# Decay to the chunk's end on ScalarE, and score blocks summed on VectorE ahead of the products with V

### Which function is being tuned?

```python
def chunk_gla(q, k, v, log_g):
    ...
    def step(state, inp):
        q_c, k_c, v_c, g_c = inp
        b = jnp.cumsum(g_c, axis=-2)
        o_inter = jnp.einsum('bhck,bhkv->bhcv', q_c * jnp.exp(b), state)
        diff = b[:, :, :, None, :] - b[:, :, None, :, :]
        decay = jnp.exp(jnp.where(mask, diff, 0.0)) * mask_f
        scores = jnp.einsum('bhtsk,bhsk->bhts', q_c[:, :, :, None, :] * decay, k_c)
        o = o_inter + jnp.einsum('bhts,bhsv->bhtv', scores, v_c)
        b_last = b[:, :, -1:, :]
        state = (jnp.exp(b_last[:, :, 0, :])[..., None] * state
                 + jnp.einsum('bhsk,bhsv->bhkv', k_c * jnp.exp(b_last - b), v_c))
        return state, o
    ...
def bidir_gla(q, k_f, k_b, v, g_f, g_b):
    ...
    return o[:bsz] + flip(o[bsz:])
```

### What was edited?

- The differences to the chunk's end, and the exponential after them, become eight short exponentials per unit on ScalarE, which take the chunk's total as their bias.
- The masks and the blocks are put in another order: the all-ones mask for the other tile's block comes first in the second group.
- VectorE sums the four blocks of the first group into one, in the free quarter of the second group's slot, and then this and the two further blocks of the tile's own into SUMS. TensorE multiplies two blocks per pair by V instead of five.
- For the first eight groups, whose two halves lie four groups apart and so in the same slot, the first sum is done in place in two steps.
- The sums of the second group follow its mask directly; the waits that set slots free are counted by pair.

```diff
--- before.py
+++ after.py
@@ -86,10 +86,13 @@
 
 
 assert len(PAIRS[0]) == 4
-TAKEN = [{0: (), 1: (), 2: (), 3: (0,), 4: (), 5: (4, 1), 6: (5, 2), 7: (6, 3), 8: ()}.get(g, (g - 2,))
-         for g in range(NGROUP)] + [(NGROUP - 2, NGROUP - 1)]
-TAKEN_AT = {g: n + 1 for n, g in enumerate(g for turn in TAKEN for g in turn)}
-SUMS = [PART_OF[:g + 1].count(0) for g in range(NGROUP)]
+
+
+PAIR_OF = [PART_OF[:g].count(PART_OF[g]) for g in range(NGROUP)]
+NPAIR = NGROUP // 2
+FIRST_OF = {g: g - (4 if g < 8 else 1) for g in range(NGROUP) if PART_OF[g] == 1}
+TAKEN = [tuple(x for x in (g - 2,) if x >= 0 and PART_OF[x] == 1) for g in range(NGROUP)]
+TAKEN += [tuple(x for x in (NGROUP - 2, NGROUP - 1) if PART_OF[x] == 1)]
 GROUP0 = [sum(GROUPS_OF[:u]) for u in range(6)]
 
 
@@ -102,7 +105,8 @@
     masks = [same(SUB) * (s <= t) / SUB_SCALE ** 2, same(SUB) * (s >= t) / SUB_SCALE ** 2]
     for m in LEVELS + (CHUNK,):
         masks.append(same(2 * m) * ((s // m) != (t // m)))
-    for n, m in enumerate(masks + [np.ones((P, P))]):
+    masks.insert(4, np.ones((P, P)))
+    for n, m in enumerate(masks):
         c[:, O_MASK + n * P:O_MASK + (n + 1) * P] = m
     c[:, O_ID:O_ID + P] = np.eye(P)
     c[:, O_IOTA:O_IOTA + P] = t
@@ -240,6 +244,7 @@
         RB = sb("RB", [P, T])
         WARM = sb("WARM", [P, 2])
         HST = sb("HST", [P, 4, 16])
+        SUMS = sb("SUMS", [P, 4, P])
         ZB = sb("ZB", [1, 512], BF16)
         RT = sb("RT", [P, 24, 16])
         IDX = sb("IDX", [P, NT, 8], U32)
@@ -300,6 +305,8 @@
         decayed_ready = sem("decayed_ready")
         score_full = sem("score_full")
         masked = sem("masked")
+        halved = sem("first_scores_halved")
+        first_summed = sem("first_scores_summed")
         summed = sem("summed")
         av_done = sem("av_done")
         osq = sem("head_squares")
@@ -638,19 +645,12 @@
                     last.then_inc(score_full, 1)
 
                 def weighted(g):
-                    (_, _, _, head), t, part = [x for unit in SCORES for x in unit][g]
+                    (_, _, _, head), t, _ = [x for unit in SCORES for x in unit][g]
                     n = L * NGROUP + g
-                    if part:
-                        pe.wait_ge(masked, n + 1)
-                    else:
-                        pe.wait_ge(summed, L * SUMS[-1] + SUMS[g])
-                    sources = [[t, t], [t, t, 1 - t]][part]
-                    o = head_output(head, t)
-                    for c, s in enumerate(sources):
-                        last = mm(o, masked_scores(L, n)[:, c * P:(c + 1) * P], V[:, s, head * P:(head + 1) * P],
-                                  start=(part == 0 and c == 0), stop=(part == 1 and c == 2),
-                                  skip_group_check=True)
-                    last.then_inc(av_done, 1)
+                    pe.wait_ge(summed, L * NPAIR + PAIR_OF[g] + 1)
+                    o, a, dv = head_output(head, t), masked_scores(L, n), slice(head * P, (head + 1) * P)
+                    mm(o, a[:, 0:P], V[:, 1 - t, dv], start=True, stop=False, skip_group_check=True)
+                    mm(o, SUMS[:, n % 4, :], V[:, t, dv], start=False, stop=True, skip_group_check=True).then_inc(av_done, 1)
 
                 g = 0
                 for u in range(6):
@@ -665,9 +665,9 @@
 
                         groups = [[(xb[dims, 1, d, at], xb[dims, 0, d, at]) for d in range(2)] +
                                   [(xb[dims, s, 0, at], xb[dims, s, 1, at]) for s in (2, 3)],
-                                  [(xb[dims, 4, 0, at], xb[dims, 4, 1, at]),
-                                   (xb[dims, 6, 0, at], xb[dims, 5, 1, at]),
-                                   (xb[dims, 7, cross, 0:P], xb[dims, 7, cross, P:2 * P])]]
+                                  [(xb[dims, 7, cross, 0:P], xb[dims, 7, cross, P:2 * P]),
+                                   (xb[dims, 4, 0, at], xb[dims, 4, 1, at]),
+                                   (xb[dims, 6, 0, at], xb[dims, 5, 1, at])]]
                         if i == 1:
                             pe.wait_ge(decayed_ready, 10 * n + 10)
                         scores(g, groups[i])
@@ -1003,7 +1003,7 @@
 
             def head_squares(L, bank, unit):
 
-                act.wait_ge(av_done, L * NGROUP + GROUP0[unit] + GROUPS_OF[unit])
+                act.wait_ge(av_done, L * NPAIR + (GROUP0[unit] + GROUPS_OF[unit]) // 2)
                 for head in (2 * bank, 2 * bank + 1):
                     for t in range(NT):
                         n = 4 * bank + 2 * t + head % 2
@@ -1058,19 +1058,22 @@
                 for u in range(6):
                     n, xb = L * 6 + u, decayed(L, u)
                     for i in range(len(LEVELS)):
-                        act.wait_ge(diff_ready, 5 * n + (1, 3, 4)[i])
+                        act.wait_ge(diff_ready, 4 * n + (1, 3, 4)[i])
                         for role in range(2):
                             v = xb[:, 2 + i, role, :]
                             fn(v, v, ACT.Exp, scale=1.0 if role else -1.0).then_inc(exp_ready, 1)
                         if i == 0:
-                            act.wait_ge(diff_ready, 5 * n + 2)
+                            act.wait_ge(diff_ready, 4 * n + 2)
                             fn(xb[:, 1, :, :], xb[:, 0, :, :], ACT.Exp, scale=-1.0).then_inc(exp_ready, 1)
                             fn(xb[:, 0, :, :], xb[:, 0, :, :], ACT.Exp).then_inc(exp_ready, 1)
                     for turn in range(2):
                         last = fn(both_ways(xb, (5 * 2 + turn) * T, CHUNK, 0), by_chunk(G, u, turn), ACT.Exp)
                     last.then_inc(exp_ready, 1)
-                    act.wait_ge(diff_ready, 5 * n + 5)
-                    fn(xb[:, 6, :, :], xb[:, 6, :, :], ACT.Exp).then_inc(exp_ready, 1)
+                    for turn in range(2):
+                        for c in range(T // CHUNK):
+                            d, at = (c + turn) % 2, slice(c * CHUNK, (c + 1) * CHUNK)
+                            last = fn(xb[:, 6, turn, at], G[:, d, u, at], ACT.Exp, scale=-1.0, bias=TOT[:, d, u, c:c + 1])
+                    last.then_inc(exp_ready, 1)
                     if u > 3:
                         head_squares(L, u - 4, u - 4)
                 head_squares(L, 2, 3)
@@ -1466,12 +1469,6 @@
                            part_of(G, u * T, [[6 * T, 2], [SUB, T // SUB], [1, SUB]]),
                            part_of(G, u * T + SUB // 2 - 1, [[6 * T, 2], [SUB, T // SUB], [0, SUB]]),
                            ALU.subtract).then_inc(diff_ready, 1)
-                    if part == 3:
-                        for turn in range(2):
-                            last = tt(both_ways(xb, (6 * 2 + turn) * T, CHUNK, 0),
-                                      part_of(TOT, turn * 24 + u * 4, [[(25, -23)[turn], 2], [2, 2], [0, CHUNK]]),
-                                      by_chunk(G, u, turn), ALU.subtract)
-                        last.then_inc(diff_ready, 1)
 
                 def diagonal(u):
                     n, xb = L * 6 + u, decayed(L, u)
@@ -1548,7 +1545,7 @@
                         dve.wait_ge(sums_ready, L + 1)
 
                     if (part, piece) == ("gv", 1):
-                        for i in range(4):
+                        for i in range(3):
                             difference(0, i)
                     elif (part, piece) == ("hv", 0):
                         diagonal(0)
@@ -1571,28 +1568,52 @@
                         dve.wait_ge(masks_in, 16)
                     w = 384 if PART_OF[g] else 512
                     dve.wait_ge(score_full, n + 1)
-                    if g >= 4:
-                        dve.wait_ge(av_done, L * NGROUP + TAKEN_AT[g - 4])
+                    if g >= 4 and PART_OF[g - 4] == 1:
+                        dve.wait_ge(av_done, L * NPAIR + PAIR_OF[g - 4] + 1)
+                    elif g >= 4:
+                        dve.wait_ge(first_summed, L * NPAIR + PAIR_OF[g - 4] + 1)
                     elif L:
-                        dve.wait_ge(av_done, L * NGROUP)
+                        dve.wait_ge(av_done, L * NPAIR)
                     tt(masked_scores(L, n)[:, 0:w], psum[4 + n % 4][:, 0:w], CST[:, O_MASK + PART_OF[g] * 512:][:, 0:w],
                        ALU.mult).then_inc(masked, 1)
 
-                def add_up(g):
+                def add_up(to, source, first, count):
+
+                    blocks = source[:, first * P:(first + count) * P].rearrange("p (m t) -> p t m", m=count)
+                    return nc.vector.tensor_reduce(to, blocks, mybir.AxisListType.X, ALU.add)
+
+                def first_sum(g):
+
+                    n, source = L * NGROUP + g, L * NGROUP + FIRST_OF[g]
+                    dve.wait_ge(masked, source + 1)
+                    if g >= 8:
+                        dve.wait_ge(av_done, L * NPAIR + PAIR_OF[g - 4] + 1)
+                    a = masked_scores(L, source)
+                    if source % 4 == n % 4:
```

(22 more changed lines are left out.)

### What did one profiled run look like?

One profiled execution on the slowest core, in us unless ns is written; L12 is line 12 of the kernel. 1 busy time (PEld: TensorE's weight loads), 2 busy tenths in 40 slices (PEclk: granted clock), 3 DMA queues, 4 the chain that ended last, 5 costly groups with the idle time before them and its releaser, 6 DMA issues.

```text
span 1741.9 us, 24708 instructions
## 1 busy us (share of the span) xinstructions
PE 1653.1 (95%) x9365; PEld 1456.4 (84%) x9365; DVE 1375.1 (79%) x1312; ACT 1086.0 (62%) x1109; POOL 126.3 (7%) x160
## 2 busy tenths in 40 slices
PE   6979799999999788999999999999999999999986
PEld 6978799999999678888888888888888888888876
DVE  5588865555647987898898998998998988988975
ACT  5453543343745335777777777777777777777765
POOL 0027400000000760000000000000000000000000
PEclk9995899999999679999999999999999999999999
DMA  9530055655464004699999999999999999999970
GB/s 321 173 122 1 1 170 194 193 181 187 140 193 151 19 1 146 234 361 348 380 352 347 371 361 344 373 360 342 368 358 352 362 359 357 360 337 380 354 275 25
DMA packets 180915, 446.43 MB, mean 256 GB/s; under 512 B 8044, under 2 KB 82424, under 8 KB 180856
## 3 DMA queue, kind: packets, MB, share of 16 engines
q1 hardware_dynamic: 180856, 445.61, 71.9%
HBM read 444.54 MB, written 1.05 MB: 256 GB/s over the span
## 4 chain that ended last, share of the span: by engine, by line
PE 60%; DVE 4%; issue 1%; ACT 1%; DVEq 0%; ACTq 0%
PE bank L540 18%; PE bank L542 18%; PE bank L541 18%; PE bank L773 2%; PE bank L783 1%; PE bank L650 1%; PE bank L637 1%; DVE X L1458 1%; DVE W L1374 1%; DVE X L1578 1%; ACT W L954 1%; DVE X L1471 0%; PE bank L803 0%; PE bank L802 0%; DVE X L1481 0%
## 5 line engine op out<-in xcount | busy, mean ns | idle before, releaser
L1374 DVE TENSOR_TENSOR W<-ring,W 128x2048 fp32r<-128x2048 f32 x421 | 963.1, 2290 | 245.7 <-ACT W L954 243.9
L954 ACT ACTIVATE W<-ring 128x2048 fp32r<-128x2048 f32 x421 | 806.4, 1918 | 338.7 <-PE bank L542 337.1
L540 PE MATMUL bank<-W,VH 128*128 128x512 f32 x896 | 351.7, 393 | 1.2 <-DVE W L1374 1.2
L542 PE MATMUL bank<-W,VL 128*128 128x512 f32 x896 | 349.1, 390 | 0.0
L541 PE MATMUL bank<-W,VH 128*128 128x512 f32 x896 | 348.7, 389 | 0.0
L540 PE MATMUL bank<-W,HH 128*128 128x512 f32 x536 | 210.9, 394 | 4.6 <-DVE HL L1789 4.6
L541 PE MATMUL bank<-W,HH 128*128 128x512 f32 x536 | 209.4, 391 | 0.0
L542 PE MATMUL bank<-W,HL 128*128 128x512 f32 x536 | 209.4, 391 | 0.0
L540 PEld LDWEIGHTS bank<-W,VH 128*128 128x128 f32 x896 | 168.2, 188 | 36.3 <-issue 2.0
L542 PEld LDWEIGHTS bank<-W,VL 128*128 128x128 f32 x896 | 168.2, 188 | 35.3
L541 PEld LDWEIGHTS bank<-W,VH 128*128 128x128 f32 x896 | 168.3, 188 | 33.8
(11 more groups left out here) (262 smaller groups left out, 2291.8 us busy)
## 6 DMA issues: line engine op xcount, KB each, us to landing
ring<-in_w_exp_gate_dram SPq DMA_DIRECT2D x112, 1024.0 KB, 5.8
ring<-in_w_exp_up_dram SPq DMA_DIRECT2D x112, 1024.0 KB, 5.3
ring<-in_w_exp_down_dram SPq DMA_DIRECT2D x112, 1024.0 KB, 5.2
ring<-in_w_in_dram SPq DMA_DIRECT2D x34, 1024.0 KB, 5.7
ring<-in_w_dense_gate_dram SPq DMA_DIRECT2D x11, 1024.0 KB, 5.2
ring<-in_w_dense_up_dram SPq DMA_DIRECT2D x11, 1024.0 KB, 5.3
ring<-in_w_dense_down_dram SPq DMA_DIRECT2D x11, 1024.0 KB, 5.0
ring<-in_w_out_dram SPq DMA_DIRECT2D x8, 1024.0 KB, 5.9
```

The lines of the kernel that those rows point to most:

```text
L540: mm(out, left[0], right[0], start=start, stop=False, skip_group_check=True)
L542: return mm(out, left[1], right[0], start=False, stop=stop, skip_group_check=True)
L954: fn(W[:, n % SPLIT_RING, 0, :], ring[:, n % RING, :], ACT.Copy).then_inc(high_ready, 1)
L1374: tt(W[:, s, 1, :], ring[:, n % RING, :], W[:, s, 0, :].bitcast(F32), ALU.subtract).then_inc(split_ready, 1)
```

### What were the times without the change?

| | |
|---|---|
| time, median of 3 | 1743.42 us |
| profiled execution | 1743.69 us, span 1741.9 us |
| TensorE busy | 1653.1 us (95%) |
| VectorE busy | 1375.1 us (79%) |
| ScalarE busy | 1086.0 us (62%) |
| GpSimd busy | 126.3 us (7%) |
| first score product, last product with V, layer 0 | 128.6 us, about 211.3 us |
| the same, layer 1 | 578.2 us, about 658.6 us |

### What did the forecast say?

VectorE's 65.8 us of scan work were to become the floor. Per layer, 1.8 us ahead of the first scores plus 3 to 7 us of waits, 10 to 17 us over two layers, gave 1731 us, range 1721 to 1741.

### Did it help?

New time over old: 0.9948, so faster.

The changed kernel took 1733.26 us, median of five (1733.0 to 1734.69), against 1743.63 us of the kernel before on the same chip. The ratio is 0.9948, 95% interval 0.9936 to 0.9959: about 10 us faster. The profiled execution has a span of 1731.2 us, 10.7 us less than before.

A forecast was written before the change was run, and what follows sets the result against it.

The forecast's parts named there:

- 1.8 us per layer ahead of the first scores: Ahead of each layer's first scores, where TensorE idled 8.5 us for V: removing the differences there saves 1.8 us.
- VectorE's load hardly moves: In each layer's scan VectorE loses 17.3 us, gains some 18 to 19 us of sums and 3 us of short waits.
- The 65.8 us that were to be the floor of the scan: VectorE's 65.8 us of work in the scan, taken as nearly unchanged, become the scan's lower limit.
- 3 to 7 us of VectorE's waits come back: Per layer, 3 to 7 us return from VectorE's waits for TensorE, of which it had 15.7 in the scan.
- the saved products at 21 us per layer: TensorE loses 48 of 80 products with V per layer, about 21 us; only the TensorE-bound part can shorten the scan.
- pairs were to start 4.5 us apart in place of 6.0: In the TensorE-bound stretch two pairs of masks start 6.0 us apart for twelve products; nine take about 4.5.
- strongest way to 1752 us: Strided sums at half the rate, TensorE's half clock kept into the output projection: 1752 us; slower by over 0.2%: 0.07.
- the 10 to 17 us of the forecast: Total gain over two layers, from 1.8 us ahead of the first scores and 3 to 7 us of waits per layer.
- the short waits: In the scan, 3 us more on VectorE per layer, since each sum waits for the mask just ahead of it.

### Why was the prediction right, and which of its terms were not?

**The main cause.** Most of the gain comes from one half of the change: the differences to the chunk's end left VectorE. With that half alone the kernel took 1735.34 us and 1734.49 us in two sets of runs, 8.9 and 9.4 us less than the kernel before beside them; with both halves it took 1733.3 us, 10.4 to 10.6 us less. With the other half alone (sums on VectorE, two products with V instead of five) it took 1747.2 us, 3 us more than before. The differences had cost VectorE 10.6 us per layer, two of them in a stretch ahead of the first scores in which TensorE stood idle for 8.5 us behind VectorE. In the kernel before, from 118 to 210 us:

```profile
L1471 DVE TENSOR_TENSOR X<-TOT,G 128x256 f32<-128x256 f32 x12 | 10.6, 922 | 0.0
```

With the differences alone moved, the stage from the first copy into TOT to the reciprocal of the first twelve head norms fell from 91.3 to 85.9 us in layer 0 and from 88.9 to 84.5 in layer 1, 2.3 and 2.2 of it ahead of the first scores. Another account would be that ScalarE, which no longer waits for the differences, delivers the operands sooner. No run takes the two apart, but in layer 0's stage before TensorE waited 8.5 us for V and 7.5 us for VectorE's other results, while its weight loads waited 0.2 us for GpSimd's. The clock alone doesn't explain it either: layer 1's stage shortened by 4.4 us at a mean granted clock of 0.72, where it had been 0.73.

**"1.8 us per layer ahead of the first scores": right in kind, a little more in size.** It measured 2.3 us in layer 0: the stretch from the first copy into TOT to the end of V fell from 10.0 to 7.7 us. Besides the 1.8 us, the multiplication by K behind them took 1.21 us instead of 1.74.

**"VectorE's load hardly moves": wrong, and this was the mis-sized term.** Some 17.3 us of differences and additions were to go from the scan, and the new sums to cost 18 to 19 us per layer, by the time of a 512-wide mask. The sums took 26.5 us (12.5 for the twelve of four blocks, 9.5 for the sixteen of three, 4.5 for the in-place steps). The sum of four blocks takes 1.04 us where a mask with as many elements takes 0.68, and it had been put at 0.65. So VectorE's work in the scan itself went from 65.6 to 71.9 us in layer 0, and not further only because the other differences and the multiplications by Q and K took some 3 us less. The 65.8 us that were to be the floor of the scan did not set it: it took 77.2 us.

**"3 to 7 us of VectorE's waits come back": right as a net sum in layer 0, with both of its parts larger, and too much for layer 1.** In layer 0 the waits for TensorE fell from 15.7 to 4.1 us, by 11.6; the added work took back 6.3 of them and short waits between its own operations 1.2, and the scan from the first scores on shortened by 4.1 us. In layer 1 it shortened by 1.3 us only, below the forecast. There the kernel before had the mean granted clock at 0.73 over the stage instead of 0.64 and only 11.3 us of waits for TensorE, of which 9.5 went, against 6.9 us of added work. TensorE's clock after the change is 0.66 and 0.68: the two layers became alike, 84.9 and 85.4 us, where they had been 91.3 and 88.9.

**TensorE's part.** The prediction put the saved products at 21 us per layer and let only the part count that lay where TensorE was the pace. The second half of this was right, and the runs put it lower still: with five products and the decay moved, the stages take 85.9 and 84.5 us, with two 84.9 and 85.4. Moving the sums on top of that turned 19.5 us of waiting in layer 0 into 13.3 us of VectorE's work and 4.1 us of waiting, which is nearly even. Where TensorE was the pace, pairs were to start 4.5 us apart in place of 6.0; the two distances measured were 3.4 and 4.1 us, with VectorE's masks waiting 0.55 and 1.29 us for TensorE. With the sums in place and three repeated products per pair added again, the kernel took 1739.31 us, 6 us more than after the whole change and 4 us more than with the decay alone: the smaller number of products pays for the sums and leaves at most some 2 us of gain.

**The way to a slower kernel.** The prediction's strongest way to 1752 us had the sums at half the estimated rate and the half clock held into the output projection. The first came about in part (1.04 us where 0.65 were estimated), the second not in layer 0: the granted clock from 210 to 230 us was 1.00. In layer 1 it was 0.50 from 650 to 655 us and 0.79 from 655 to 660, and the part behind that stage took 1.1 us more than before. With the sums alone the clock was 0.50 from 215 to 220 us, in the kernel that was slower than before.

**The number.** The time of 1733.26 us is 2.3 us above the forecast of 1731. That it came so near is in part luck. The two stages gave 9.9 us, just under the 10 to 17 us of the forecast, and 0.8 us net came from the parts around them, which the forecast had at nothing. In layer 0 VectorE's added work was 6.3 us where 1 to 2 had been estimated; that more waits could be given back and that the short waits were 1.2 us where 3 had been put made up for it.

### What carries over to other kernels?

When an engine alternates between being the pace and waiting for another, write down its work and its waits over the stage: a change that lifts the other engine's load at the price of its own is worth the waits less the new work. Here, on top of the moved decay, that was 15.4 less 13.3 us in layer 0, and the stage became 1.0 us shorter there and 0.9 us longer in layer 1. Work that moves to an engine with room needs no such trade: ScalarE was busy for 33 of 91 us, and the differences that went there gave most of the gain. Price a strided reduction from a row of its own kind and not from an elementwise operation of the same size, and try the halves of a double change one at a time.

### What did the runs show of the hardware?

Where VectorE's operations with two inputs in SBUF and GpSimd's run side by side, one or both take longer in these rows; VectorE's reductions don't. In VectorE's timeline of the changed kernel:

```profile
156.93 1.21 DVE L1476 SCALAR_TENSOR_TENSOR X<-X,Q 128x512 f32<-128x512 f32 x1
...
171.92 1.06 DVE L1583 TENSOR_REDUCE X<-X 128x128 f32<-128x512 f32 x1
...
174.66 0.68 DVE L1476 SCALAR_TENSOR_TENSOR X<-X,Q 128x512 f32<-128x512 f32 x1
175.26 0.68 DVE L1478 SCALAR_TENSOR_TENSOR X<-X,K 128x512 f32<-128x512 f32 x1
...
198.64 1.04 DVE L1583 TENSOR_REDUCE X<-X 128x128 f32<-128x512 f32 x1
```

and in GpSimd's:

```profile
156.69 0.91 POOL L1330 TENSOR_TENSOR X<-X,Q 128x256 f32<-128x256 f32 x1
...
171.93 0.73 POOL L1330 TENSOR_TENSOR X<-X,K 128x256 f32<-128x256 f32 x1 [4.99 <-ACT X L1064]
172.62 0.73 POOL L1330 TENSOR_TENSOR X<-X,Q 128x256 f32<-128x256 f32 x1
175.27 1.27 POOL L1330 TENSOR_TENSOR X<-X,K 128x256 f32<-128x256 f32 x1 [1.92 <-ACT X L1064]
...
195.82 0.40 POOL L1330 TENSOR_TENSOR X<-X,EF 128x128 f32<-128x128 f32 x1
```

The multiplication by Q took 1.21 us while GpSimd was at work and 0.68 in its pause from 173.35 to 175.27 us; GpSimd's own multiplication took 0.91 us beside it and 0.73 beside the reduction. At 175.27 us it is GpSimd alone that is held up: its operation took 1.27 us, and VectorE's multiplication by K beside it 0.68. The reduction took 1.06 us beside GpSimd and 1.04 at 198.64 us, when GpSimd's last operation of the scan had ended. The Trainium skill, "SBUF — State Buffer", section "Who interferes with whom", says of Trainium2 that a reduction never contends with GpSimd, and that an operation with two SBUF inputs does contend with a GpSimd operation that reads SBUF; these rows agree. In the run whose sums of four blocks took only three, the mean of the 256-wide differences rose from 650 to 682 ns; that the freed time brought more of them beside GpSimd's work is inferred from this rule.

A sum of three blocks, 384 elements to 128, takes 0.59 us, and one of four, 512 to 128, takes 1.04 us, although it reads only a third more. Both read elements 512 bytes apart, and the same twelve sums took 0.59 us when they left out their fourth block. Why the fourth costs 0.45 us stays open. The in-place form for the first four pairs, two additions of 256 and 128 elements, took 0.42 and 0.29 us in a pause of GpSimd and up to 0.94 and 0.70 beside its work.

ScalarE's eight exponentials of 64 elements per unit, in place of one of 512, add 8.5 us to its busy time per layer (33.15 to 41.68). GpSimd waited 0.7 us for them in layer 0's scan, where it had waited 1.4 us for the one before.
